# Routing of an expert layer in three groups of tiles inside the output projection

### What is the reference?

```python
h = x + concat(gla_out, att_out) @ w_out          # (2, 8192, 1024)
u = rmsnorm(h, norm2_w)
g_logits = u @ wg + bg                            # 4 groups
g_sel = argmax(g_logits); g_w = softmax(g_logits)[g_sel]
e_logits = u @ we[g_sel] + be[g_sel]              # 8 experts of that group
top_v, top_i = top_k(e_logits, 2)
weights = g_w * softmax(top_v)
expert = g_sel * 8 + top_i                        # 2 of 32 experts for each token
for each (token, expert, w):
    h[token] += w * (silu(u @ w_gate[expert]) * (u @ w_up[expert])) @ w_down[expert]   # d_ff 512
return rmsnorm(h, final_norm_w)
```

### Which lines change?

The 16 tiles are cut into three groups: tiles 0 to 7, 8 to 11 and 12 to 15. For each group the experts and weights, the ranks, the row numbers, the overflow blocks and the scatters are computed on their own, with the offset of each expert's newest overflow block, the number of blocks of each expert and their total carried from group to group; a group's ranks start from the counts of all tiles before it. Groups 0 and 1 stand between the iterations of the tile loop on VectorE, TensorE and ScalarE, and the scatters of tiles 0 to 3 stand between two casts on GpSimd. The router's product has one PSUM buffer where it had two, and VectorE reads it ahead of the residual sum. ScalarE clears both overflow weight buffers. The load of the fourth expert's weights is issued behind the scatters. The five shifted sums over 32 experts become one scan, and the four products by group become one. The diff is cut to its core; the operations of `route_a`, `route_b` and `place_a` that are not shown are those of `route()` and `place()` on a group's tiles.

```diff
+        NG = 8
+        AR.off = MC
...
+        ovz = [arena_t[:][:, OVW + 6144 * i:OVW + 6144 * (i + 1)] for i in range(2)]
...
-        plg = puz
+        plg = puz[0]
...
+        GRP = ((0, 8), (8, 12), (12, 16))
+        NR0, NR = 3, 58
+        rkp, cntp = puz[1][:, 64:320], puz[1][:, 320:352]
+
         def pe_C(e):
+            def ranks(g):
+                a, b = GRP[g]
+                nt = b - a
+                e.wait_ge(d_rt, NR0 + NR * g + 21)
+                e.matmul(rkp[:, 0:nt * NEXP], lhsT=trib[:, 0:128], rhs=r_oh[:, a:b, :].rearrange("p t x -> p (t x)"), start=True, stop=False)
+                for t in range(a):
+                    e.matmul(rkp[:, 0:nt * NEXP].rearrange("p (t x) -> p t x", t=nt), lhsT=trib[:, 128:256],
+                             rhs=r_oh[:, t:t + 1, :].broadcast_to([128, nt, NEXP]), start=False, stop=False)
+                for t in range(a, b - 1):
+                    m = b - 1 - t
+                    e.matmul(rkp[:, (t + 1 - a) * NEXP:nt * NEXP].rearrange("p (t x) -> p t x", t=m), lhsT=trib[:, 128:256],
+                             rhs=r_oh[:, t:t + 1, :].broadcast_to([128, m, NEXP]), start=False, stop=(t == b - 2))
+                for t in range(b):
+                    ins = e.matmul(cntp, lhsT=trib[:, 128:256], rhs=r_oh[:, t, :], start=(t == 0), stop=(t == b - 1))
+                ins.then_inc(p_rk, 1)
...
+                if n == 13:
+                    ranks(0)
...
-                    if j > 1:
-                        e.wait_ge(d_lg, j - 1)
+                    if j > 0:
+                        e.wait_ge(d_lg, j)
                     for c in range(8):
-                        ins = e.matmul(plg[j % 2][:, 0:36], lhsT=u2Tf[j % 2][:, c, :], rhs=wr[:, c, :], start=(c == 0), stop=(c == 7))
+                        ins = e.matmul(plg[:, 0:36], lhsT=u2Tf[j % 2][:, c, :], rhs=wr[:, c, :], start=(c == 0), stop=(c == 7))
...
-            e.wait_ge(d_lg, NTO)
-            e.wait_ge(d_rt, 28)
-            ohf = r_oh.rearrange("p t x -> p (t x)")
-            e.matmul(pf[0][:, :], lhsT=trib[:, 0:128], rhs=ohf, start=True, stop=False)
-            for t in range(NTO - 1):
-                n = NTO - 1 - t
-                e.matmul(pf[0][:, (t + 1) * NEXP:].rearrange("p (t x) -> p t x", t=n), lhsT=trib[:, 128:256],
-                         rhs=r_oh[:, t:t + 1, :].broadcast_to([128, n, NEXP]), start=False, stop=(t == NTO - 2))
-            for t in range(NTO):
-                ins = e.matmul(pf[1][:, 0:NEXP], lhsT=trib[:, 128:256], rhs=r_oh[:, t, :], start=(t == 0), stop=(t == NTO - 1))
-            ins.then_inc(p_rk, 1)
+                if n == NTO:
+                    ranks(1)
+
+            ranks(2)
...
+            def weights(g):
+                nt = GRP[g][1] - GRP[g][0]
+                e.wait_ge(d_rt, NR0 + NR * g + 2)
+                e.activation(out=r_ex4[:, 0:nt, :], in_=r_dg[:, 0:nt, :], func=AF.Exp).then_inc(a_rt, 1)
+                e.wait_ge(d_rt, NR0 + NR * g + 14)
+                e.activation(out=r_e2[:, 0:nt], in_=r_t2[:, 0:nt], func=AF.Exp).then_inc(a_rt, 1)
...
+            weights(1)
+            weights(2)
+
+            for b in range(2):
+                e.wait_ge(st_h2[b], 16 * (NTO // 2))
+            e.wait_ge(pl_u2, NTO)
+            e.wait_ge(p_rt, NTO)
+            for i in range(2):
+                e.activation(out=ovz[i], in_=onec.broadcast_to([128, 6144]), func=AF.Copy, scale=0.0).then_inc(a_ov, 1)
...
-            def route():
...
-            def place():
...
+            def route_a(g):
+
+                a, b = GRP[g]
+                nt, r = b - a, NR0 + NR * g
...
+                e.wait_ge(d_lg, b)
+                e.wait_ge(d_rt, r)
+                if g > 0:
+                    e.wait_ge(a_rt, 2 * g)
+                e.tensor_reduce(out=gmax, in_=lg4, axis=AX.X, op=ALU.max).then_inc(d_rt, 1)
+                e.wait_ge(d_rt, r + 1)
...
+            def route_b(g):
...
+                e.wait_ge(d_rt, r + 20)
+                e.tensor_tensor(out=r_oh[:, a:b, :], in0=r_oab[:, 0:nt, 0, :], in1=r_oab[:, 0:nt, 1, :], op=ALU.add).then_inc(d_rt, 1)
...
+            def place_a(g):
...
+                e.wait_ge(p_rk, g + 1)
+                e.wait_ge(d_rt, r + 31)
+                e.tensor_scalar(out=r_x, in0=cntp, scalar1=-float(CAP), scalar2=None, op0=ALU.add).then_inc(d_rt, 1)
...
+                e.wait_ge(d_rt, r + 34)
+                e.tensor_tensor(out=r_add, in0=r_nb, in1=r_nbo, op=ALU.subtract).then_inc(d_rt, 1)
+                e.wait_ge(d_rt, r + 35)
+                e.tensor_tensor_scan(out=r_cum, data0=cm[:, 3, 0:NEXP], data1=r_add, initial=0.0, op0=ALU.mult, op1=ALU.add).then_inc(d_rt, 1)
+                e.wait_ge(d_rt, r + 36)
+                e.tensor_scalar(out=r_cumt, in0=r_cum, scalar1=r_tot, scalar2=None, op0=ALU.add).then_inc(d_rt, 1)
...
+            def place_b(g):
...
+                e.scalar_tensor_tensor(out=p1, in0=rk, scalar=float(CAP), in1=down(r_A, nt), op0=ALU.is_ge, op1=ALU.mult).then_inc(d_rt, 1)
+                e.tensor_tensor(out=p2, in0=rk, in1=down(r_thr, nt), op=ALU.is_ge).then_inc(d_rt, 1)
...
+                e.wait_ge(d_rt, r + 50)
+                e.tensor_copy(out=idx12[:, a:b, :], in_=r_s12[:, 0:nt, :]).then_inc(d_idx, 1)
...
+            def blocks_of(g):
...
+                e.wait_ge(d_rt, r + 53)
+                e.tensor_tensor(out=eidv, in0=r_ek, in1=r_eg, op=ALU.add).then_inc(d_rt, 1)
+                e.scalar_tensor_tensor(out=r_tB, in0=r_add, scalar=0.0, in1=r_B, op0=ALU.is_gt, op1=ALU.mult).then_inc(d_rt, 1)
...
+                if n > 2:
+                    j = n - 3
+                    e.wait_ge(p_rt, j + 1)
+                    e.tensor_tensor(out=LG[:, j, :], in0=plg[:, 0:36], in1=rbbc, op=ALU.add).then_inc(d_lg, 1)
...
-                if n > 2:
-                    j = n - 3
-                    e.wait_ge(p_rt, j + 1)
-                    e.tensor_tensor(out=LG[:, j, :], in0=plg[j % 2][:, 0:36], in1=rbbc, op=ALU.add).then_inc(d_lg, 1)
...
-            e.wait_ge(st_h2[0], 16 * (NTO // 2))
-            e.wait_ge(st_h2[1], 16 * (NTO // 2))
-            e.wait_ge(pl_u2, NTO)
-            e.wait_ge(p_tu, 2 * NTO)
-            route()
-            place()
-            e.wait_ge(d_wrow, 2)
-            e.wait_ge(a_rt, 2)
-            e.memset(wgo[0], 0.0).then_inc(d_ov, 1)
-            e.memset(wuo[0], 0.0).then_inc(d_ov, 1)
-            e.memset(wdo[0], 0.0).then_inc(d_ov, 1)
+                if n == 10:
+                    route_a(0)
+                if n == 11:
+                    route_b(0)
+                if n == 13:
+                    place_a(0)
+                if n == 14:
+                    place_b(0)
+                    blocks_of(0)
+                if n == 15:
+                    route_a(1)
+                    route_b(1)
+                if n == 17:
+                    place_a(1)
+                    place_b(1)
+                    blocks_of(1)
+
+            route_a(2)
+            route_b(2)
+            place_a(2)
+            place_b(2)
+            blocks_of(2)
...
+            def scatter(a, b):
+                for io in range(a, b):
+                    for c in range(2):
+                        e.indirect_dma_start(out=XB[:, :], out_offset=bass.IndirectOffsetOnAxis(ap=idx12[:, io, c:c + 1], axis=0),
+                                             in_=u2ti[:, io, :], in_offset=None, bounds_check=bound, oob_is_err=False).then_inc(st_xb, 16)
...
+                if io == 14:
+                    e.wait_ge(pl_u2, 4)
+                    e.wait_ge(d_idx, 1)
+                    scatter(0, 4)
             e.wait_ge(pl_u2, NTO)
-
-            e.wait_ge(d_lg, NTO)
+            scatter(4, 8)
+            e.wait_ge(d_idx, 2)
+            scatter(8, 12)
+            e.wait_ge(d_idx, 3)
+            scatter(12, 16)
+            e.wait_ge(d_wrow, 2)
             load_expert(e, 3)
-            e.memset(wgo[1], 0.0).then_inc(pl_ov, 1)
-            e.memset(wuo[1], 0.0).then_inc(pl_ov, 1)
-            e.memset(wdo[1], 0.0).then_inc(pl_ov, 1)
-            e.wait_ge(d_idx, 3)
-            for io in range(NTO):
-                e.indirect_dma_start(out=XB[:, :], out_offset=bass.IndirectOffsetOnAxis(ap=idx1[:, io:io + 1], axis=0),
-                                     in_=u2ti[:, io, :], in_offset=None, bounds_check=bound, oob_is_err=False).then_inc(st_xb, 16)
-                e.indirect_dma_start(out=XB[:, :], out_offset=bass.IndirectOffsetOnAxis(ap=idx2[:, io:io + 1], axis=0),
-                                     in_=u2ti[:, io, :], in_offset=None, bounds_check=bound, oob_is_err=False).then_inc(st_xb, 16)
             e.wait_ge(st_xb, 32 * NTO)
...
-            e.wait_ge(pl_ov, 3)
-            e.wait_ge(d_ov, 3)
+            e.wait_ge(a_ov, 2)
```

More of the change, by code:

```diff
@@ L141, in build_program @@
         rvec = sb("rvec", [128, 170])
-        idx1 = sb("idx1", [128, NTO], I32)
-        idx2 = sb("idx2", [128, NTO], I32)
+        idx12 = sb("idx12", [128, NTO, 2], I32)
```

(169 more changed lines are left out.)

124 lines of the change are left out of this document (18 added, 106 removed).

### Where does the old version spend its time?

The page is one execution under the profiler, slowest core; times in us unless marked ns, Lnnn a source line. Parts: engine busy times, 40 slices in busy tenths (PEclk is TensorE's granted clock), DMA queues, the critical chain, the costliest instruction groups (busy, mean ns, idle before and its releaser), DMA issues.

```text
span 1652.7 us, 32313 instructions; the slowest of 8 cores (1614.7 to 1652.7 us)
## 1 busy us (share of the span) xinstructions
PE 1168.2 (71%) x10108; PEld 740.8 (45%) x10108; DVE 820.7 (50%) x1770; ACT 642.3 (39%) x1539; POOL 629.3 (38%) x713
## 2 busy tenths in 40 slices
PE   2889999998547666739940687868788878787500
PEld 1445555555224444516630454545555545555300
DVE  1446767665435368964463243433343433333367
ACT  2646676666457996653410111111111111111133
POOL 1225555543334343313337353534443444443100
PEclk8999999999655798969965798989998999999855
DMA  9678988974679669368724299999999999999898
GB/s 190 149 142 162 165 163 147 156 156 100 122 191 210 183 175 247 120 163 267 239 95 192 53 168 227 172 183 214 183 213 185 223 186 213 183 215 194 284 280 330
DMA packets 115138, 307.37 MB, mean 186 GB/s; under 512 B 35764, under 2 KB 69812, under 8 KB 96604
## 3 DMA queue, kind: packets, MB, share of 16 engines
q0 software_dynamic: 47424, 166.28, 53.3%
q1 hardware_dynamic: 67548, 139.02, 27.7%
HBM read 533.48 MB, written 133.39 MB: 404 GB/s over the span
## 4 chain that ended last, share of the span: by engine, by line
PE 40%; DMA 28%; issue 11%; ACT 7%; DVE 6%; POOL 5%; POOLq 1%; SPq 1%; ACTq 0%; DVEq 0%
DMA arena<-XB,arena 16%; PE p_pf L458 9%; PE p_pf L1801 5%; PE p_pf L1750 4%; DMA out<-arena 3%; PE p_pf L478 3%; ACT arena L1219 2%; PE p_pf L1762 2%; DMA arena<-KS 2%; DMA arena<-w_in 2%; PE p_pb L1195 2%; DMA H<-arena 1%; PE p_pf L499 1%; DMA KS<-arena 1%; PE p_pb L1347 1%
## 5 line engine op out<-in xcount | busy, mean ns | idle before, releaser
L458 PE MATMUL p_pf<-arena 128*128 128x512 bf16 x1024 | 239.7, 383 | 6.2 <-DMA arena<-w_in 6.2
L1750 PE MATMUL p_pf<-arena 128*128 128x192 bf16 x2048 | 183.9, 251 | 7.0 <-issue 4.8
L1750 PEld LDWEIGHTS p_pf<-arena 128*128 128x128 bf16 x2048 | 176.0, 100 | 22.7 <-issue 17.6
L1838 ACT ACTIVATE arena<-p_pf 128x192 f32<-128x192 f32 x128 | 39.0, 329 | 362.3 <-PE p_pf L1750 342.5
L458 PEld LDWEIGHTS p_pf<-arena 128*128 128x128 bf16 x1024 | 97.2, 99 | 114.5 <-issue 10.6
L1219 ACT ACTIVATE arena<-p_pf,arena 128x512 bf16<-128x512 f32 x192 | 128.5, 824 | 28.2 <-PE p_pf L1168 27.4
L1653 POOL DMA_INDIRECT arena<-ewg,arena x30 | 31.0, 1034 | 281.4 <-PE p_pf L1801 271.4
L1762 PE MATMUL p_pf<-arena 128*128 128x512 bf16 x480 | 112.5, 378 | 16.7 <-DVE arena L1918 8.5
L1918 DVE TENSOR_TENSOR arena<-arena,p_pf 128x192 bf16<-128x192 f32 x128 | 42.7, 353 | 135.7 <-ACT arena L1838 101.7
L1195 PE MATMUL p_pb<-arena 128*64 128x128 bf16 (+1 forms) x1280 | 68.2, 247 | 48.8 <-POOL arena L1241 19.3
L1241 POOL TENSOR_TENSOR arena<-arena 128x512 bf16<-128x512 bf16 x48 | 57.0, 1188 | 102.5 <-ACT arena L1219 102.5
(11 more groups left out here) (264 smaller groups left out, 2630.3 us busy)
## 6 DMA issues: line engine op xcount, KB each, us to landing
arena<-xw SPq DMA_DIRECT2D x48, 512.0 KB, 6.0
arena<-ewg POOLq DMA_DIRECT2D x22, 1024.0 KB
arena<-ewu POOLq DMA_DIRECT2D x22, 1024.0 KB
arena<-ewd POOLq DMA_DIRECT2D x22, 1024.0 KB, 28.2
XB<-arena SPq DMA_DIRECT2D x19, 1032.0 KB, 17.4
arena<-YT SPq DMA_DIRECT2D x16, 1024.0 KB, 11.7
WGS<-ewg POOLq DMA_DIRECT2D x10, 1024.0 KB, 12.7
WUS<-ewu POOLq DMA_DIRECT2D x10, 1024.0 KB, 13.0
```

Of the source, the lines that this page charges most:

```text
L458: ins = e.matmul(t[:, 0:c1 - c0], lhsT=xnT[i % 2][:, c, :], rhs=wtile[c0][:, c, :], start=(c == 0), stop=(c == 7))
L1750: ins = e.matmul(pf[u % 3][:, t * 256:t * 256 + CAP], lhsT=w[:, c, fc * 128:(fc + 1) * 128], rhs=xT[ex % 2][:, c, :], start=(c == 0), stop ...
L1838: e.activation(out=sgb[q % 2][:, 0:CAP], in_=pf[u % 3][:, 0:CAP], func=AF.Silu).then_inc(a_sl, 1)
```

### What were the times without the change?

| | us |
|---|---|
| three runs | 1651.1, 1668.86, 1733.56 |
| median | 1668.86 |
| profiled execution, device time | 1654.24 |
| its span on the slowest core (core 6) | 1652.7 |
| spans of the eight cores | 1614.7 to 1652.7 |

### What was expected?

The prediction took a serial tail of 69 us between logits and scatter landing as the bound. Saving 38 - 18 = 20 us, less 2 us for the load, took the profiled 1654 to about 1636; it predicted 1637 us, range 1618 to 1659.

### Faster or slower?

New time over old: 1.0098, so slower.

The changed kernel is slower: the ratio of its time to that of the kernel before is 1.0098, 95% interval 1.0062 to 1.0135 (20 runs of each, medians 1669.6 and 1666.6 us). The profiled execution took 1656.5 us; its slowest core, core 2, has a span of 1655.0 us.

What follows compares the result with a forecast made beforehand.

Steps and rivals of the forecast that it cites:

- The tail shrinks from 69 us to 31: Between last router logits and last scatter landing: only the third group stays behind the loop, 31 us in place of 69.
- the loop pays only 10 us: In the tile loop on VectorE: some 115 inserted operations, about 40 us, hold back residual sum and norm, charged 10 us.
- GpSimd is no limit: On GpSimd behind the loop: its last 24 scatters take 30 us from about 845, then it waits for row numbers.
- Group 1's placement costs 8 us: Ahead of group 2's work: group 1's placement runs first and is charged 8 us.
- The moved load costs 2 us: Fourth expert's load, moved ahead of the overflow gathers: most fits the expert stage's first stretch, DMA share 0.45; 2 us charged.
- The way to the other side: Eight loop iterations stretch 5 us each, first overflow block stalls 12 us: 1680 us; slower by over 2% had chance 0.07.

### Why was the prediction wrong?

It forecast 1637 us, 17 below the profiled 1654, and the kernel became 1% slower (ratio 1.0098, interval 1.0062 to 1.0135), some 16 us.

The main cause is that the routing arithmetic of the first group stood in the tile loop where VectorE cannot hide it: in the mean of eight cores the loop became 25.4 us longer, where 10 were forecast. The tail behind the loop's last norm scale became 19.5 us shorter, where the forecast had 30 (38 less 8 for group 1's placement), and the gate, behind which all engines wait for a weight load, 8.1 us longer, where it had 2. The three differences, 15.4, 10.5 and 6.1 us, are 32 of the 33 us between forecast and measurement.

1. *The tail shrinks from 69 us to 31, as one group in place of three stands behind the loop.* The parts were right: group 2's operations up to its row numbers took from 886.3 to 902.4 us on the slowest core, ranks among them, 16 us where 18 were forecast, and 8 scatters with their landing 12.2 where 13 were.

2. *Groups 0 and 1 put about 40 us of work into the loop. VectorE is busy only 19 of 53 us there, and though the inserted pieces hold back residual sum and norm, the loop pays only 10 us.* This step failed. It named the delay and charged a quarter of the work's length for it, but a busy share says nothing of where the idle time lies. For each tile VectorE does the residual sum (the product plus the residual), waits 2.3 us for ScalarE, and does the norm scale (the tile times its norm factor): with the logits 5.1 us in a row of the 6.06 of an iteration. A piece issued behind the norm scale delays the next residual sum by all of its length but some 1 us. So iterations of 6.1 us became 11.1, 10.2, 13.0 and 14.1 on the slowest core, where the pieces in the loop, all of group 0, add up to 27.7 us, and the loop paid 25.4 us in the mean. TensorE's granted clock fell to 0.50 meanwhile, but did not set these iterations: in three of the four the residual sum started without a wait for its product. Two experiments show it. With groups 0 and 1 moved behind the loop altogether the stretch from the first residual sum to the last scatter was 177.2 us against 179.4 with them inside (cores 0 to 3): in net, the loop had hidden none of them. With the first 42 operations of group 0, 18.6 us in three pieces, issued instead seven at a time inside the 2.3 us wait for ScalarE, and the rest of group 0 behind the last tile, the loop came back from 124.0 to 101.6 us, 4.6 above its 97.0 before the change, and the stretch to 162.8, though the tail grew by 5.8. Of the 18.6 us, 5.0 were collisions with GpSimd's casts, which went away with the move; the other 13.6 us cost the loop 4.6 at most.

3. *GpSimd is no limit.* Right for the scatters, but its casts reach into VectorE's work. Five small operations of groups 0 and 1 that ran beside casts of 2.0 us took 1.99, 1.68, 1.86, 1.69 and 2.56 us on core 2, and 0.19, 0.23, 0.16, 0.43 and 0.19 where the groups stood behind the loop: 8.6 us in sum, 6.2 of it in the loop. Each ended within 0.3 us of the cast's end. The Trainium skill, SBUF — State Buffer, section "SBUF: two separate sides", says that VectorE and GpSimd share a port pair as an exclusive lock, which goes for a whole instruction to whichever starts first, on VectorE's side an operation with two SBUF inputs or in a two-port mode. The traces agree in four of the five, for these started behind the cast, and a reduction, a reciprocal and operations that read PSUM ran beside the same casts in 0.2 to 0.4 us. The fifth started 0.5 us ahead of its cast, while GpSimd was busy with a scatter, and the third has one SBUF input only. That the lock is the mechanism was not tried apart.

4. *Group 1's placement costs 8 us.* It took 12.6, from 873.3 to 885.9 us, and ahead of it group 1's choice of experts, 8.8 us, stood behind the last norm scale, which the sum had left out. TensorE meanwhile waited 8.5 us for its one logits buffer, and between choice and placement VectorE then stood idle for 3.9 us until TensorE gave the next logits and for 2.4 us more until ScalarE gave the weights. With the logits read ahead of each piece the stretch fell by 6.5 us, 4.4 of it in the tail, while the long iterations stayed (12.9 and 14.0 us). These are why the tail gave 19.5 us and not 30.

5. *The moved load costs 2 us, as the expert stage has DMA time to spare.* The DMA time was indeed to spare: the expert stage did not grow (720.6 and 719.5 us). But the load stands ahead of the gate, and GpSimd's drain there waited 10.7 us, where it had taken 3.65. From the last scatter to the first product of the expert stage it is 11.6 us before and 19.7 after. With the load issued behind the gate, and nothing else changed, it was 11.2 us, with a drain of 3.4 us, and the ratio 1.0035 (0.9998 to 1.0072). The 8.1 us at the gate are more than the 5.9 that loop and tail lose together (25.4 - 19.5); without it the grouping comes out within 0.4% of the kernel before, and not clearly apart from it.

The way to the other side that the prediction gave, stretched iterations and a stall by the moved load, is what happened in kind, though the stall came at the gate and not at an overflow block.

### What carries over to other kernels?

Before work is put into a loop on an engine that is half idle, look in the timeline for what that engine waits on and put the work into that wait, in pieces no longer than it; behind the last operation of the loop's chain it costs nearly its whole length, here all but 1 us. Ahead of a gate with a drain, issue only transfers that must have landed; a prefetch belongs well ahead of it or behind it. And keep small VectorE operations on SBUF away from GpSimd's casts.

### What did the runs show of the hardware?

- GpSimd's drain at the gate waited for the loads that GpSimd had issued: it took 3.4 to 3.7 us with only landed scatters ahead of it, and 10.7 to 11.5 us on the eight cores of the changed kernel with 3 MB of loads issued just before, with the DMA engines at 0.70 and 282 GB/s meanwhile.
- A VectorE operation of 0.2 us beside a GpSimd cast of 2.0 us can last as long as the cast: 1.99 us.
- While VectorE's pieces held TensorE up, its granted clock fell to 0.50 and 16 f32 products of 128x36 took 3.60 us, against 1.87 at the loop's pace.
- VectorE or ScalarE stood still for 5 to 15 us on cores of die 1, between the loop's last tiles and the last ranks, at places where the trace shows no release ("remote", "another core or an unknown queue"): ScalarE for 6.6 us on core 5 and 13.6 on core 7 of the changed kernel, VectorE for 8 to 15 us on cores 4 to 7 with the groups behind the loop and for 5 to 7 us on these four with the logits read ahead. In this stretch the kernel before has none; at the start of its expert stage it has pauses of 4.7 to 7.0 us with the same mark, on cores 4 to 7 as well. What it is was not tried.
